# Down weights of an expert loop asked for from a second queue, GpSimd's, beside SyncE's

## What was changed

For places 2 to 31, the four down transfers of an expert are asked for by GpSimd's queue, in a loop of its own that reads the expert's number and its buffers' wait from the same table. SyncE's loop keeps the eight gate and up transfers. Each transfer waits for the same read as before and goes into the same buffer; down transfers have landing semaphores of their own, and the counts that TensorE waits for follow from that.

```diff
+        down_landed = [sem(f"down_landed{n}") for n in range(NRING)]
...
             w, uses = weight(place, s), (place * IT_SLOTS + s) // NRING
-            return 16 * ((NPRE + w) // NSLOT + 1 + uses if w < NSLOT else 1 + uses)
+            down = sum(1 for n in range(w, place * IT_SLOTS + s + 1, NRING) if by_pool(n // IT_SLOTS, n % IT_SLOTS))
+            if by_pool(place, s):
+                return 16 * down
+            return 16 * ((NPRE + w) // NSLOT + 1 + uses - down if w < NSLOT else 1 + uses - down)
+
+        def by_pool(place, s):
+            return s >= DC and place >= 2
+
+        def landed_signal(place, s):
+            w = weight(place, s)
+            return down_landed[w] if by_pool(place, s) else weight_landed(w)
...
             def fetch(at, place):
-                e, before_last, last = expert_at(at), last_item(at - 2), last_item(at - 1)
-                for s in range(IT_SLOTS):
-                    if s < DC:
-                        wait_read(s + 4, before_last)
-                    else:
-                        wait_read(s - DC, last)
+                e, before_last = expert_at(at), last_item(at - 2)
+                for s in range(DC):
+                    wait_read(s + 4, before_last)
                     load(e, s, place)
...
+            def fetch_down(at, place):
+
+                e = pool.value_load(itemtab[0:1, ds(at + (E + 1), 1)], min_val=0, max_val=E - 1)
+                last = pool.value_load(itemtab[0:1, ds(at, 1)], min_val=1, max_val=NI - 1) - 1
+                for s in range(DC, IT_SLOTS):
+                    pool.wait_ge(slot_used, last * 10 + (USED0 + s - DC + 1))
+                    w, k = weight(place, s), 2 * (s - DC)
+                    pool.dma_start(weight_buffer(w).rearrange("p (k c) -> p k c", k=2),
+                                   a["exp_w_dn"][0, ds(e, 1), k * P:(k + 2) * P, :].rearrange("a (p k) c -> p (a k) c", p=P))\
+                        .then_inc(down_landed[w], 16)
+
+            wait_taken(pool, TURN["place"])
+            with pool.Fori(0, (E - 2) // TURNOF) as turn:
+                for x in range(TURNOF):
+                    fetch_down(turn * TURNOF + (2 + x), 2 + x)
...
             def wait_weights(s, place):
-                pe.wait_ge(weight_landed(weight(place, s)), weight_count(place, s))
+                pe.wait_ge(landed_signal(place, s), weight_count(place, s))
```

More of the change, by code:

```diff
@@ L496, in load @@
             def load(e, s, place):
+                assert s < DC or isinstance(e, int)
                 w = weight(place, s)
```

## The program it belongs to

```python
def _moe(h, r_w, r_b, w_gu, b_gu, w_dn, b_dn):
    logits = (h @ r_w + r_b).astype(jnp.float32)
    top_v, top_i = lax.top_k(logits, TOP_K)             # 4 of 32
    top_w = jax.nn.softmax(top_v, axis=-1)
    combine = jnp.sum(jax.nn.one_hot(top_i, N_EXPERTS, dtype=jnp.float32) * top_w[..., None], axis=-2)
    ...
    for e in range(N_EXPERTS):
        gu = h @ w_gu[e] + b_gu[e]                      # 1024 -> 2048, f32
        gate = jnp.minimum(gu[..., :D_FF], SWIGLU_LIMIT)
        up = jnp.clip(gu[..., D_FF:], -SWIGLU_LIMIT, SWIGLU_LIMIT)
        act = (up + 1.0) * (gate * jax.nn.sigmoid(SWIGLU_ALPHA * gate))
        out = out + combine[..., e:e + 1] * (act @ w_dn[e] + b_dn[e])   # 1024 -> 1024
    return out
```

## Where the time went without the edit

| | before |
|---|---|
| median of 3 runs | 1386.3 us (1383.51 to 1386.43) |
| the profiled execution's own time | 1386.87 us |
| its span in the profile | 1385.1 us |
| PE busy | 1288.2 us (93%) |
| DVE busy / ACT busy / POOL busy | 511.3 / 278.0 / 22.6 us |
| bytes moved by DMA | 471.60 MB, mean 340 GB/s over the span |
| SyncE's queue (q1) / GpSimd's queue (q0) | 462.65 MB / 7.75 MB |
| issue to landing, gate and up transfers / down transfers | 25.5 to 25.8 us / 19.8 to 19.9 us (medians) |

### One profiled run, no edit

One profiled execution on the slowest core, in us unless ns is written; L12 is line 12 of the kernel. 1 busy time (PEld: TensorE's weight loads), 2 busy tenths in 40 slices (PEclk: granted clock), 3 DMA queues, 4 the chain that ended last, 5 costly groups with the idle time before them and its releaser, 6 DMA issues.

```text
span 1385.1 us, 29551 instructions
## 1 busy us (share of the span) xinstructions
PE 1288.2 (93%) x12035; PEld 606.9 (44%) x12035; DVE 511.3 (37%) x1180; ACT 278.0 (20%) x529; POOL 22.6 (2%) x38
## 2 busy tenths in 40 slices
PE   5999999999998999999997978889999999999995
PEld 3556566666654433343332323323433344333332
DVE  3243234222365433343333313323433344333435
ACT  1230004101013222222221212112222222222222
POOL 0000000000000000000000000000000000000000
PEclk9999998978997999999999989889999999999998
DMA  9978244303429999999999999999999999999994
GB/s 375 382 305 312 59 155 153 124 18 140 136 69 391 408 420 385 421 397 421 381 420 422 421 421 420 422 420 421 421 421 421 421 421 421 422 420 414 416 414 189
DMA packets 72423, 471.60 MB, mean 340 GB/s; under 512 B 8016, under 2 KB 8160, under 8 KB 21056
## 3 DMA queue, kind: packets, MB, share of 16 engines
q1 hardware_dynamic: 69632, 462.65, 81.2%
q0 software_dynamic: 2432, 7.75, 2.1%
q10 hardware_dynamic: 288, 0.11, 0.0%
HBM read 465.63 MB, written 4.85 MB: 340 GB/s over the span
## 4 chain that ended last, share of the span: by engine, by line
PE 72%; DMA 14%; SPq 8%; issue 2%; DVE 2%; ACT 1%; DVEq 0%; ACTq 0%
PE bank L1037 21%; PE bank L1055 11%; PE bank L738 10%; DMA ring<-in_exp_w_dn 10%; SPq L506 7%; PE bank L1011 4%; DMA arena<-in_exp_w_dn 4%; PE bank L997 4%; PE bank L687 3%; PE bank L877 3%; PE bank L736 2%; PE bank L920 2%; PE bank L1018 2%; PE bank L1046 1%; PE bank L1031 1%
## 5 line engine op out<-in xcount | busy, mean ns | idle before, releaser
L1037 PE MATMUL bank<-ring,arena 128*32 128x512 f32 x2176 | 258.1, 619 | 15.1 <-DMA ring<-in_exp_w_gu 15.1
L1788 DVE TENSOR_SCALAR arena<-bank 128x256 f32<-128x256 f32 x56 | 23.8, 425 | 495.9 <-PE bank L1037 495.9
L1782 DVE TENSOR_TENSOR gates<-gates,bank 128x1280 f32<-128x1280 f32 x112 | 166.6, 1488 | 89.2 <-PE bank L1011 89.2
L1037 PE MATMUL bank<-arena 128*32 128x512 f32 x1408 | 162.1, 602 | 11.9 <-DMA arena<-in_exp_w_gu 11.9
L1055 PE MATMUL bank<-ring,arena 128*32 128x256 f32 x2240 | 136.6, 382 | 14.4 <-ACT arena L1320 9.0
L1037 PEld LDWEIGHTS bank<-ring,arena 128*32 128x32 f32 x2176 | 66.0, 112 | 181.6 <-issue 138.7
L738 PE MATMUL bank<-arena,ring 128*128 128x320 f32 (+1 forms) x464 | 142.4, 468 | 0.0
L738 PEld LDWEIGHTS bank<-arena,ring 128*128 128x128 f32 (+1 forms) x464 | 92.8, 204 | 51.5 <-issue 20.9
L1317 ACT ACTIVATE arena<-arena 128x256 f32<-128x256 f32 x56 | 23.4, 417 | 397.7 <-DVE arena L1788 397.7
L1055 PEld LDWEIGHTS bank<-ring,arena 128*32 128x32 f32 x2240 | 64.9, 109 | 76.1 <-ACT arena L1320 17.2
L1011 PE MATMUL bank<-arena 32*128 32x320 f32 x904 | 92.7, 480 | 0.7 <-issue 0.7
(11 more groups left out here) (299 smaller groups left out, 1054.5 us busy)
## 6 DMA issues: line engine op xcount, KB each, us to landing
ring<-in_exp_w_gu SPq DMA_DIRECT2D x152, 1024.0 KB, 25.5
arena<-in_exp_w_gu SPq DMA_DIRECT2D x104, 1024.0 KB, 25.8
ring<-in_exp_w_dn SPq DMA_DIRECT2D x80, 1024.0 KB, 19.8
arena<-in_exp_w_dn SPq DMA_DIRECT2D x48, 1024.0 KB, 19.9
ring<-in_ada_w SPq DMA_DIRECT2D x24, 1024.0 KB, 19.4
ring<-in_w_in SPq DMA_DIRECT2D x18, 1024.0 KB, 10.4
ring<-in_w_out SPq DMA_DIRECT2D x4, 1024.0 KB, 7.1
ring<-in_w_in SPq DMA_DIRECT2D x4, 528.0 KB, 11.3
```

The source lines that it names most:

```text
L1037: last = mm(out[part(g), :, :], h2g[:, chunk(k)], w[:, :, columns(g)], start=False, stop=(k == DC - 1), tile_position=(0, CAP * g))
L1782: TT(acc, acc, upper[:, :, 0:T], ALU.add).then_inc(summed, 1)
```

## Expected

From 678 us on transfers were taken to set the pace, at 421 GB/s, with TensorE all but balanced in the second stretch. 1386.3 us plus 10.7 (7 at the end, 3.5 at about 946 us) gave about 1397 us, range 1381 to 1411.

## Timing with the edit

The edit cost 3.0% of the run time.

The kernel with the change took 1427.8 us (median of 4 runs, 1424.45 to 1429.75), the one before 1386.4 us: a ratio of 1.0301 (95% interval 1.0274 to 1.0328), 41 us slower. The profiled execution took 1426.0 us, with a span of 1424.3 us.

The account below looks back on a forecast made before the run.

Parts of the forecast that it names:

- the order of arrival: Places 2 to 31: two queues that both hold work share the engines, so arrival order changes; no byte removed, +10.7 us in all.
- an equal share of two queues: Kernel end: the four down transfers are done with four others after about 20 us; a gate and up transfer lands last.
- The payment at the end: Last expert: 8.3 us of work behind the last landing, a gate and up transfer, where before 1.07 us was left: +7 us.
- the last one was to land at 1366 us still: Kernel end: the last gate and up transfer lands at 1366 us instead of about 1356 us.
- once more at about 946 us: Where TensorE leaves the stretch in which it waits, the end's +7 us can be paid again; half counted, +3.5 us.
- The rival that was named: A second issuer fills the 553 to 678 us gap and similar ones, winning 5 to 10 us: 1378 us; chance of faster 0.19.

## Afterwards

### Why the prediction was right in its cause and wrong in its size

**The main cause.** An expert's tokens are worked on in items of 32; the experts stand at places 0 to 31, and their weights pass through 20 buffers of 1 MB. With two queues that both hold work, the transfers of down weights take half the rate from the gate and up weights that TensorE reads first: gate and up transfers landed 4.97 us apart beside the other queue and 2.48 us apart without it. So the gate and up weights land last, and TensorE falls 9 to 11 us behind at the first item of places 3, 5, 7 and 9 and once more at the last item. The four add up to 39.3 us and the last is 8.7 us; 0.8 us between them and 3.4 us after them are won back, and the loop had begun 4.0 us earlier in that profile: 39.3 + 8.7 - 0.8 - 3.4 - 4.0 = 39.8 us, where the last item was measured 39.7 us late.

Seen from the transfers, it is two things. They rest more while TensorE is behind, so that the last one landed 28.3 us later (it is read from 1394.65 us on, before from 1366.37); and behind the last landing 10.9 us more is left to do than before. Together that is the 39.2 us between the two spans.

That it is the order was shown by runs. Putting the order back by waits, with both queues kept, brought the time to 1394.0 us, and one queue that was GpSimd's alone took 1394.8 us, each 10 us over before. With SyncE asking for down and GpSimd for gate and up, it was 1423.1 us. So most of the loss is the order, not whose queue it is.

**What was right.** The forecast was slower, by the order of arrival, at an equal share of two queues, and the share is shown by the 4.97 and 2.48 us. The payment at the end was put at 7 us, for the work that is left when a gate and up transfer is the last to land. It measured 10.9 us, and the change made for the last five places alone cost 11.0 us (1395.4 against 1384.4 us). The difference lies in two places: from the last gate and up matmuls to the first down matmul it took 5.4 us instead of the 4.0 of before, with matmuls at a lower clock, and behind the loop TensorE waited 3.05 us for ScalarE instead of 0.90.

**The step that failed** is that, but for the order, the transfers were taken to run as before: the last one was to land at 1366 us still, with at most one more payment, "once more at about 946 us", of which half was counted, +3.5 us. The last one landed at 1394.6 us, 28.3 us later. At 946 us nothing was paid: the items' delay was 33.6 us ahead of it and 32.8 us behind it. It was paid four times between 500 and 735 us instead, at 9.1, 10.7, 8.8 and 10.7 us, and the change made for places 2 to 11 alone took 1419.2 us, 35 us over before. The forecast had placed a payment only where TensorE leaves a stretch in which it waits for transfers. It left out the stretch ahead of 735 us, where compute and transfers are balanced:

- Up to about 735 us an expert of one item stands ahead of one with three (two for the last). Items that wait for nothing follow each other every 15.27 us, and 1 MB takes 2.49 us at 421 GB/s. Four items are 4 x 15.27 = 61.1 us of TensorE; the 24 transfers of two experts are 24 x 2.49 = 59.8 us. Neither has time to spare.
- When TensorE has waited 9 us, the last item of three reads its weights 9 us later. Until then all 20 buffers are taken and nothing can be asked for (SyncE's queue asks for nothing for 33.8 us and GpSimd's for 51.6 us, until 544 and 541 us), so the transfers rest: 49 GB/s between 530 and 540 us, where it was 295. The next expert's weights are then late again. From 440 to 720 us the rate fell from 403 to 364 GB/s, which is 280 x 39 / 421 = 26 us of transfers at full rate, most of the 28.3 us.
- From 735 to 950 us experts of one and two items alternate, 45.8 us of TensorE against 59.8 us of transfers. The transfers never rest there (421 GB/s from 720 to 960 us, before and after) and TensorE waits anyway; the items' delay stays between 32.5 and 35.2 us, with no new payment. The order is not free there, though: with the change made for places 2 to 11 alone, TensorE won 10.0 us back at the second expert that was in order again, and 5.1 us of them were lost at the next item.
- Behind that, up to the last two experts, each expert has two items, and after the change TensorE waits for no transfer from 974 to 1380 us: the weights have landed by the time they are read, in either order.

That payments don't add up in general is seen where the change was made for places 12 to 31 alone: it took 1405.6 us, with 10.1 us paid at its first single-item expert and 9.3 us at the end. The first of these is not seen where the early places have the change too.

**The rival that was named**, that a second issuer would fill the gaps in the transfers between 553 and 678 us (403 GB/s) and win 5 to 10 us, has the sign wrong: the gaps grew, to 370 GB/s in that stretch. They were there because all buffers were taken, not because a request came late: with the experts of three items spread out, and no change of queue, the kernel before moved 415 instead of 406 GB/s from 480 to 720 us and took 1381.6 us. The Trainium skill says on its page "DMA: Bandwidth & Descriptors", section "Issuing engines are not separate DMA queues", that requests from several engines run on the same 16 engines, and that only issue time is saved. Here that saving bought nothing, by the 1427.8 us.

**What stays open.** One queue of GpSimd's alone, and two queues with the order put back, were each 10 us over before. In both, the transfers end later (the last landed weight is read from 1373.96 and 1371.41 us on, before from 1366.37), and they move a little less: 401 and 397 GB/s from 480 to 720 us against 406, and 414 and 416 GB/s from 950 to 1330 us against 419. Why was not found. Whether two queues of SyncE's kind share in the same way was not tried.

### What to carry to other kernels

Here one queue already asked for the data in the order in which it is read, with the transfers at the limit or close to it. A second queue had nothing to win and spoiled that order: what is read last took half the rate from what is read first. Ask, stretch by stretch, whether a wait can be made good: it can't where compute and transfers are balanced and all buffers are held during the compute, and there one late arrival costs both sides, again at each expert. If transfers are to be split over queues, it helped to keep the two from holding work at once: that brought 1427.8 us down to 1394.0 us, which is still 10 us more than one queue of SyncE's.

### What the runs showed of the hardware that was not expected

Longer waits went with slower matmuls behind them. In the kernel after, TensorE waited 3.50, 2.46 and 0.50 us for the last three gate and up transfers of the last item. The granted clock was 0.53 of full speed between 1388 and 1398 us, that is mostly the lower of the two levels (1.2 GHz), and the eight matmuls on the last of these transfers took 1.94 us. Before, with one wait of 1.26 us, the clock was 1.00 between 1350 and 1358 us and the same eight took 1.07 us.

```profile
1388.00:1398.00 10.00, 7.04 (x48) 1.46 (x44) 1.27 (x4) 0.42 (x1) 0.00 (x0) 0.53 0.49 202
```

So part of a payment seems to be clock: of the 9.1 us at the first item of place 3, the waits are 0.29 + 3.84 + 2.12 = 6.3 us, and the matmuls behind the last two took 1.59 and 1.94 us instead of 1.07. And GpSimd's requests themselves are cheap: 120 of them added 64 us to its busy time, about 0.53 us each, none of which TensorE waited for.
